# An eighth place for down weights, paid for with two of four gather buffers and one of two factor buffers

**Profiler page.** One profiled execution on the slowest core, in us unless ns is written; L12 is line 12 of the kernel. 1 busy time (PEld: TensorE's weight loads), 2 busy tenths in 40 slices (PEclk: granted clock), 3 DMA queues, 4 the chain that ended last, 5 costly groups with the idle time before them and its releaser, 6 DMA issues.

```text
span 787.8 us, 12170 instructions
## 1 busy us (share of the span) xinstructions
PE 694.5 (88%) x5003; PEld 532.7 (68%) x5003; DVE 318.0 (40%) x701; ACT 165.7 (21%) x323; POOL 123.9 (16%) x189
## 2 busy tenths in 40 slices
PE   2589999999999999999999999779999988788820
PEld 1289989879899889999997455555565554455500
DVE  2162232135688773322234765425232322211235
ACT  4062222221154442112110111111111111100001
POOL 2400000410006001000000100123333332222112
PEclk9989999999999999999999999769999999988975
DMA  9843546856143438421105972779999999999873
GB/s 293 331 160 140 215 174 267 324 215 222 54 133 118 151 105 331 169 69 67 55 27 177 415 294 87 255 291 400 415 414 413 411 413 417 416 414 416 356 302 151
DMA packets 40399, 198.48 MB, mean 252 GB/s; under 512 B 8174, under 2 KB 8358, under 8 KB 24720
## 3 DMA queue, kind: packets, MB, share of 16 engines
q1 hardware_dynamic: 31088, 175.42, 57.3%
q0 software_dynamic: 8352, 21.81, 8.0%
q10 hardware_dynamic: 904, 0.47, 0.3%
HBM read 188.54 MB, written 17.40 MB: 261 GB/s over the span
## 4 chain that ended last, share of the span: by engine, by line
PE 81%; DMA 6%; DVE 4%; issue 4%; ACT 2%; SPq 1%; POOL 1%; POOLq 0%; DVEq 0%
PE bank L1632 31%; PE bank L1878 16%; PE bank L1833 7%; PE bank L1900 7%; DMA arena<-in_w_in 5%; PE bank L1776 4%; PE bank L1871 2%; PE bank L1773 2%; PE bank L1570 2%; PE bank L1668 2%; PE bank L1731 1%; PE bank L1794 1%; PE bank L1895 1%; DMA arena<-y_scratch 1%; PE bank L1714 1%
## 5 line engine op out<-in xcount | busy, mean ns | idle before, releaser
L1632 PE MATMUL bank<-h_parts,w_parts 128*128 128x260 f32 x2160 | 273.4, 286 | 0.8 <-DVE w_parts L1068 0.6
L1632 PEld LDWEIGHTS bank<-h_parts,w_parts 128*128 128x128 f32 x2160 | 263.8, 189 | 9.9 <-issue 8.2
L1878 PE MATMUL bank<-arena,arena_b 128*64 128x256 f32 x704 | 89.8, 412 | 13.5 <-issue 9.1
L1068 DVE TENSOR_TENSOR w_parts<-arena,w_parts 128x1024 fp32r<-128x1024 f32 x46 | 56.2, 1222 | 71.3 <-ACT w_parts L897 71.1
L1878 PEld LDWEIGHTS bank<-arena,arena_b 128*64 128x64 f32 x704 | 57.6, 148 | 39.5 <-issue 12.3
L1422 DVE TENSOR_TENSOR arena_b<-bank,arena_b 128x128 f32<-128x128 f32 x32 | 9.3, 292 | 129.8 <-ACT arena_b L1000 129.7
L897 ACT ACTIVATE w_parts<-arena 128x1024 fp32r<-128x1024 f32 x46 | 48.4, 1052 | 55.9 <-DMA arena<-in_w_in 41.9
L829 POOL DMA_INDIRECT y_scratch<-arena_b x32 | 33.2, 1037 | 161.9 <-DVE arena_b L1447 154.4
L1833 PE MATMUL bank<-arena,arena_b 128*128 128x512 f32 x128 | 56.7, 597 | 0.0
L1878 PE MATMUL bank<-arena_b 128*64 128x256 f32 x320 | 40.1, 407 | 6.1 <-issue 5.3
L1900 PE MATMUL bank<-arena,arena_b 128*64 128x512 f32 x176 | 42.3, 593 | 0.8 <-DVE arena_b L1428 0.8
(11 more groups left out here) (301 smaller groups left out, 761.1 us busy)
## 6 DMA issues: line engine op xcount, KB each, us to landing
arena<-in_w_gate_up SPq DMA_DIRECT2D x44, 1024.0 KB, 29.1
arena<-in_w_in SPq DMA_DIRECT2D x46, 512.0 KB, 4.9
arena<-in_w_ada SPq DMA_DIRECT2D x22, 1024.0 KB, 7.2
arena<-in_w_down SPq DMA_DIRECT2D x20, 1024.0 KB
arena_b<-in_w_gate_up SPq DMA_DIRECT2D x20, 1024.0 KB
arena_b<-in_w_down SPq DMA_DIRECT2D x20, 512.0 KB
arena_b<-in_x_prompt SPq DMA_DIRECT2D x8, 512.0 KB, 7.8
arena_b<-q_scratch POOLq DMA_DIRECT2D x3, 1024.0 KB, 5.7
```

The costliest lines, as they stand in the source:

```text
L1068: dve.tensor_tensor(w_parts[:, n % 2, 1], ring[:, n % WRING], w_parts[:, n % 2, 0], ALU.subtract).then_inc(s_wlo, 1)
L1632: ins = pe.matmul(ps[s][:, 0:HALF], w_parts[:, n % 2, wp, k], h_parts[:, hp, k, s * HALF:(s + 1) * HALF], start=(k == 0 and hp == 1), stop ...
L1878: ins = pe.matmul(ps[2 + b][R * hh:R * hh + R, 0:2 * P], hTe[:, b, c * P + jj * R:c * P + jj * R + R], w_gu[slot][jj][:, c, :, hh * P:(hh ...
```

**Starting point.**

| what | value |
|---|---|
| median of 3 runs | 789.54 us (789.35 to 789.87) |
| profiled execution, its own time | 789.53 us |
| its span | 787.8 us |
| PE busy | 694.5 us, 88% of the span |
| DVE busy | 318.0 us, 40% |
| ACT busy | 165.7 us, 21% |
| POOL busy | 123.9 us, 16% |
| first turn of expert rows starts | 520.76 us |
| down matmuls of the first expert end | 535.95 us |
| down matmuls of expert 29 end | 744.94 us |
| from 540 to 634 us | PE busy 94.00 us, PEclk 1.00, DMA 414 GB/s |
| from 635 to 750 us | PE busy 95.34 of 115 us, PEclk 0.91, DMA 405 GB/s |

**Computes.**

```python
def _hier_moe(h, w_rg, b_rg, w_re, b_re, w_gate_e, w_up_e, w_down_e):
    ...
    top_v, top_i = lax.top_k(le_sel, TOP_K_IN_GROUP)
    w_top = jax.nn.softmax(top_v, axis=-1) * p_top
    ...
    a = jnp.einsum('btd,edf->btef', h, w_gate_e)
    b = jnp.einsum('btd,edf->btef', h, w_up_e)
    return jnp.einsum('btef,efd->btd', jax.nn.silu(a) * b * combine[..., None], w_down_e)
```

**Change tried.** The down ring gets an eighth place, in three parts, and its load for expert 7 is issued with that for expert 6, before the loop of loads. The room comes from `hg`, which falls from four buffers to two, from `factor`, which falls from two to one, and from a scratch tile of the overflow lists, which is now filled in two halves. GpSimd gathers two experts ahead instead of four. Four semaphores are merged into others, and the load of the last gain waits for one expert more.

```diff
-DSLOTS = 7
+DSLOTS = 8
 YB = 2
+HB = 2
...
+        dn_at.append([region("SPLIT", 3 * D, D), region("M", 3 * D + 512, 512), region("QK", 2 * D + 512, 512)])
...
-        hg = cube(region("SPLIT", 2 * D, 2 * D), EUN)
+        hg = cube(region("SPLIT", 2 * D, D), HB)
...
-        factor = cube(region("QK", 2 * D, D), 2)
+        factor = region("QK", 2 * D, 512)
...
             load_down(4, 4, 0)
-            for part in range(2):
-                load_down(6, 6, part)
+            for e in (6, 7):
+                for part in range(len(dn_at[e])):
+                    load_down(e, e, part)
...
+            sp.wait_ge(s_y, NE - 1)
             sp.dma_start(gfin_b, g_final.rearrange("(o d) -> o d", o=1).to_broadcast([P, D])).then_inc(s_xl, 16)
...
             def gather(e, j):
-                apart(s_t, e - EUN + 1)
+                apart(s_t, e - HB + 1)
                 ix = index_of(e, j, 0, gi, s_gx)
-                pool.indirect_dma_start(out=hg[:, j], out_offset=None, in_=h_d,
+                pool.indirect_dma_start(out=hg[:, j % HB], out_offset=None, in_=h_d,
...
-            for e in range(EUN):
+            for e in range(HB):
                 gather(e, e)
             for e in range(NE):
-                if e + EUN < NE:
-                    gather(e + EUN, e % EUN)
+                if e + HB < NE:
+                    gather(e + HB, (e + HB) % EUN)
                 scatter(e, e % EUN)
...
-                dve.tensor_scalar(factor[:, b], gate_h, slot_col[:, b, 0:1], slot_col[:, b, 1:2], ALU.mult, ALU.add
+                dve.tensor_scalar(factor, gate_h, slot_col[:, b, 0:1], slot_col[:, b, 1:2], ALU.mult, ALU.add
                                   ).then_inc(s_fct, 1)
...
                 for c in range(4):
-                    ins = pe.transpose(ps[b][:, c * P:(c + 1) * P], hg[:, j % EUN, c::4], idn)
+                    ins = pe.transpose(ps[b][:, c * P:(c + 1) * P], hg[:, j % HB, c::4], idn)
                 ins.then_inc(s_t, 1)
```

More of the change, by code:

```diff
@@ L197, in hybrid_step @@
         dn_at.append([region("QK", D, D), region("M", 7 * D, D)])
+        dn_at.append([region("SPLIT", 3 * D, D), region("M", 3 * D + 512, 512), region("QK", 2 * D + 512, 512)])
         w_gu = [[a.rearrange("p (c a f) -> p c a f", c=4, a=2) for a in both] for both in gu_at]
         w_dn = [[cube(a[0], FE)[:, hh] for hh in range(FE)] if len(a) == 1 else a for a in dn_at]
+        w_dn = [[[part[:, 512 * jj:512 * jj + 512] for jj in range(2)] for part in a[0:2]] for a in w_dn[0:7]]
+        w_dn.append([[dn_at[7][0][:, 512 * jj:512 * jj + 512] for jj in range(2)], dn_at[7][1:3]])
         h2T = cube(region("SPLIT", 22 * D, D), KD)
-        hg = cube(region("SPLIT", 2 * D, 2 * D), EUN)
+        hg = cube(region("SPLIT", 2 * D, D), HB)
         qk_work = 2 * AT * T - 2928
@@ L316, in hybrid_step @@
         ov_slot = oh_slot
-        owner_c = region("M", 3 * D + 512, OVER * NE).rearrange("p (o e) -> p o e", o=OVER)
+        owner_c = at_tile.rearrange("p t k e -> p (t k) e")[:, 0:OVER // 2]
         ps = [ctx.enter_context(nc.psum_tensor(f"bank{i}", [P, 512], F32)) for i in range(8)]
@@ L377, in hybrid_step @@
         s_sread = sem("s_sread")
-        s_neg = sem("s_neg")
         s_exp = sem("s_exp")
@@ L395, in hybrid_step @@
         s_smpv = sem("s_smpv")
-        s_own = sem("s_own")
         s_join = sem("s_join")
@@ L420, in hybrid_step @@
         s_ex = sem("s_ex")
-        s_exp2 = sem("s_exp2")
         s_ohw = sem("s_ohw")
@@ L573, in load_down @@
                 s1 = w_down[e] if isinstance(e, int) else w_down[bass.ds(e, 1)].rearrange("o p n -> (o p) n")
-                n = 2 * D // len(dn_at[slot])
-                sp.dma_start(dn_at[slot][part], s1[:, n * part:n * part + n]).then_inc(s_ed[slot], 16)
+                lo = sum(p.shape[-1] for p in dn_at[slot][0:part])
+                sp.dma_start(dn_at[slot][part], s1[:, lo:lo + dn_at[slot][part].shape[-1]]).then_inc(s_ed[slot], 16)
             for e in range(3):
@@ L963, in _ @@
                     if i == 0:
-                        act.wait_ge(s_neg, 1)
+                        act.wait_ge(s_high, 2)
                     for g, q, _, off, n in sheet_blocks(i % 4):
@@ L987, in _ @@
             act.wait_ge(s_ex, 1)
-            act.activation(ex, ex, ACT.Exp).then_inc(s_exp2, 1)
+            act.activation(ex, ex, ACT.Exp).then_inc(s_qexp, 1)
             def expert(e, j, last=None):
@@ L1180, in _ @@
                     dve.wait_ge(s_fold, 2)
-                    dve.tensor_scalar(negm, ps[7][:, 0:12 * H], -1.0, None, ALU.mult).then_inc(s_neg, 1)
+                    dve.tensor_scalar(negm, ps[7][:, 0:12 * H], -1.0, None, ALU.mult).then_inc(s_high, 1)
                 elif what == "samples":
@@ L1236, in _ @@
                                            ALU.mult))
-                    dve.tensor_reduce(o_own, o_all.rearrange("p b d -> p d b"), AX.X, ALU.add).then_inc(s_own, 1)
+                    dve.tensor_reduce(o_own, o_all.rearrange("p b d -> p d b"), AX.X, ALU.add).then_inc(s_self, 1)
                 elif what == "join_s":
@@ L1358, in _ @@
             dve.tensor_scalar(per_slot[:, 1, 0:NE], ps[4][:, 0:NE], 2.0 * TP - SKIP - 0.5, None, ALU.is_gt)
-            dve.wait_ge(s_exp2, 1)
+            dve.wait_ge(s_qexp, 2)
             link(dve.tensor_reduce(ptop, ex[:, 0:20].rearrange("p (t g) -> p t g", t=5), AX.X, ALU.add))
@@ L1402, in extra_lists @@
             def extra_lists():
-                link(dve.tensor_tensor(owner_c[0:1], upto[0:1].unsqueeze(1).to_broadcast([1, OVER, NE]),
-                                       iota_e[0:1, 0:OVER].unsqueeze(2).to_broadcast([1, OVER, NE]), ALU.is_le))
-                link(dve.tensor_reduce(owner_f[0:1], owner_c[0:1], AX.X, ALU.add))
+                for o in (0, OVER // 2):
+                    some = slice(o, o + OVER // 2)
+                    link(dve.tensor_tensor(owner_c[0:1], upto[0:1].unsqueeze(1).to_broadcast([1, OVER // 2, NE]),
+                                           iota_e[0:1, some].unsqueeze(2).to_broadcast([1, OVER // 2, NE]), ALU.is_le))
+                    link(dve.tensor_reduce(owner_f[0:1, some], owner_c[0:1], AX.X, ALU.add))
                 link(dve.tensor_scalar(owner_f[0:1], owner_f[0:1], float(NE - 1), None, ALU.min))
@@ L1446, in down_of @@
                     dve.wait_ge(s_sc[0], landed)
-                dve.scalar_tensor_tensor(out=ys[:, j % YB], in0=ps[5 + b][:], scalar=slot_col[:, b, 2:3], in1=factor[:, b],
+                dve.scalar_tensor_tensor(out=ys[:, j % YB], in0=ps[5 + b][:], scalar=slot_col[:, b, 2:3], in1=factor,
                                          op0=ALU.mult, op1=ALU.mult).then_inc(s_ye, 1)
@@ L1692, in _ @@
                     if g == 0:
-                        pe.wait_ge(s_neg, 1)
+                        pe.wait_ge(s_high, 2)
                     for h in range(H):
@@ L1747, in _ @@
                 elif what == "join_s":
-                    pe.wait_ge(s_own, 1)
-                    pe.wait_ge(s_self, 1)
+                    pe.wait_ge(s_self, 2)
                     for c in range(2):
@@ L1900, in down_part @@
                     ins = pe.matmul(ps[5 + b][R * jj:R * jj + R], actT[:, b, hh * R:hh * R + R],
-                                    w_dn[slot][hh][:, 512 * jj:512 * jj + 512], start=(hh == 0), stop=(hh == 1),
+                                    w_dn[slot][hh][jj], start=(hh == 0), stop=(hh == 1),
                                     skip_group_check=True)
```

**Estimate beforehand.** TensorE was to stall for each late gather: 6.06 + 6.85 + 2.05 + 0.6 + 0.7 = 16.3 us a turn, 29 turns 473 us against 209, +264, less little for the early load: about 1050 us, range 985 to 1110.

**After the run.** The kernel now needs 35.5% more time.

The changed kernel takes 1069.92 us (median of 4 runs, 1066.99 to 1071.85) against 789.44 us before (median of 4): a ratio of 1.3553, 95% interval 1.353 to 1.3576. The profiled execution took 1069.22 us, its span is 1067.4 us, 279.6 us more than before.

What follows compares the result with a forecast made beforehand.

Steps and rivals of the forecast that it cites:

- The sum, a turn of the loop of experts: Stage of experts: 6.06 + 6.85 + 2.05 + 0.6 + 0.7 = 16.3 us a turn, paid by experts 3 to 31.
- 6.06 of work at full clock: TensorE in the stage of experts: one expert without a break takes 6.06 us, turns at 587.05 and 593.11.
- 7.55 of stall: TensorE before each turn of gathered rows: 6.85 us waiting for the gather plus 0.7 for weights in flight.
- 0.7 of that for weights in flight: Gather's landing in each turn of the loop: weights in flight may add, as an estimate, 0.7 us.
- 2.65 for the clock: TensorE after each stall: gate and up matmuls +2.05 us at a lower clock, the turn about 0.6 more.
- The flight of 2.83 us: Gather on GpSimd: issued at 589.96 for 1.02 us, then 2.83 us of flight, rows landing at 593.8 at the earliest.
- the 6.85 forecast without weights: TensorE's turn of gathered rows: moves from 587.05 to about 593.9, a stall of 6.85 us for each expert.
- 2.05: Gate and up matmuls after a stall: 5.65 us instead of 3.60, taken as a lower clock's price, +2.05.
- The base: Loop of experts in the kernel before: the table's 209 us, against 29 x 16.3 = 473 us forecast, +264.
- The early load: Eighth down place: one more load of 1.05 MB starts ahead, 2.5 us at most; 787 us if gathers landed in time.
- one `factor` buffer instead of two costs nothing: VectorE's product: a single factor buffer costs nothing, since VectorE works in order.

**Why the prediction was right, and which terms were mis-sized.**

**The cause.** GpSimd works through its list in order (the scatter at 725.07 us, the gather behind it at 726.39). Behind the scatter, which waits for the expert that TensorE has just finished, it now gathers the rows that TensorE needs next, no longer those of two experts later. So product, scatter, gather and flight, which had run beside the matmuls, stand between two experts, 29 times: TensorE waited 252.8 us for gathers in all, where it had waited 4.2. The proof is a pair of runs: the kernel before with nothing changed but gathers two experts ahead instead of four took 1062.59 us, with four buffers; the changed kernel with gathers four ahead again took 788.41 us, with two. The buffers that were given away were not needed: a buffer is free as soon as its rows are turned, 0.6 us into an expert (a turn of 0.64 us from 587.05), ahead of the point at which GpSimd comes to the gather four experts on (589.96). What cost 280 us is that the lead of the gathers, the number of experts by which they run ahead, was cut together with the buffers.

**That the kernel would be slower, at about 1050 us,** because TensorE would stand still for the gather in every turn: 1069.92 was measured, within the range of 985 to 1110, and TensorE did wait for it in every turn. The mechanism was read from the trace before: the turn of one expert's rows (their transposes on TensorE) started at 587.05 us, the gather that would become due at that moment only at 589.96.

**The sum, a turn of the loop of experts.** Forecast were 16.3 us: 6.06 of work at full clock, 7.55 of stall (0.7 of that for weights in flight) and 2.65 for the clock. Measured were (1024.04 - 535.55) / 29 = 16.84 us, 6.06 + 8.58 + 2.2. That the sum came so close is in part luck, as its errors stand against each other:

- The stall, 7.55 forecast, was 248.7 us / 29 = 8.58. Two steps of it were off. The flight of 2.83 us was laid behind the whole issue of 1.02 us, though the trace counts it from the issue's start; almost undisturbed, a gather lands 2.7 to 3.3 us after that start, so 3.85 was about 1.1 too long. And the 0.7 us for weights in flight was far too little: the median landing was 6.2 us. With the weight loads cut to an eighth it was 2.8 us, the stall 166.7 / 29 = 5.75 us, 1.1 less than the 6.85 forecast without weights, and the kernel took 984.58 us, so the weights cost 2.8 us of stall in a turn (3.4 by the medians of the landing) and 85 us in all. They meet because both start from one event: an expert that ends frees places, and the loads for them run at 346 GB/s just while the gather flies. The Trainium skill (DMA: Bandwidth & Descriptors, section SWDGE vs HWDGE vs iDMA) says that the descriptors written by GpSimd and those of the sync engine's DMAs feed different internal queues of the same DMA engines, which serve them in turn; the landings of 2.8 and 6.2 us fit that, but no run here looks into the queues.
- The clock, 2.65 us forecast, cost 2.2: the busy time of gate and up was 149.3 / 29 = 5.15 us instead of 3.67 (+1.5, where 2.05 had been taken), the turn of the rows took 1.13 instead of 0.48. In a stall of 9.60 us TensorE fell from 2.4 to 1.2 GHz, and the first 3 us behind it ran at 0.50 of full speed. The Trainium skill (TensorE: Matmul & The Clock Gate, section HAM oscillation) describes a loop that waits for a DMA in every turn and starts each turn throttled; the trace agrees, with that 0.50 and a mean granted clock of 0.70 from 540 to 1020 us.

**The base.** The 209 us for 29 experts in the kernel before were right: against the 488.5 us of the changed kernel they make +279.5, and 280.5 were measured for the whole kernel. (The table before names 520.76 us as the first turn of expert rows; that is the second expert's, the first began at 519.40. And the change merges three semaphores, not four. Neither bears on the times.)

**The early load, at most 2.5 us to be won:** with gathers four experts ahead again the change is worth 1.3 us (ratio 0.9982, interval 0.9972 to 0.9991). The load does fill transfer time that had been idle (297 instead of 222 GB/s from 504 to 520 us); why only half of it comes out at the end, and whether the 1.3 us are the load's at all, was not settled. That one `factor` buffer instead of two costs nothing agrees with that run, where only one is left.

**What stays open.** The price of the lower clock is read from lengths of rows; no run took the lower clock away and left the stall.

**What to carry to other kernels.**

The number of buffers and the lead of a prefetch are two things: how far ahead a load is issued is set by its place in the issuing engine's list, and by what stands ahead of it there, as much as by when a buffer is free. Before a buffer is given up, follow one load in the trace: when is it issued, which wait of its own queue stands ahead of it, when does it land, when is it used; where the buffer is free before the issuing engine comes to the load, keep the order and give up the buffer. A lead that has vanished costs more than the flight of the load: a turn grew from 6.06 us at full clock to 16.84, and the flight was 5.8 of these 10.8 us on average; the rest was the product, the scatter and the issue ahead of it, and the lower clock behind the stall. With gathers four, three and two experts ahead and the same two buffers the kernel took 788, 842 and 1070 us.

**What the runs showed of the hardware that was not expected.**

A gather of 256 KB (128 rows of 512 float32) landed 2.7 to 3.3 us after the start of its issue when little else moved: so did the last four of the changed kernel, where the core moved 18 GB/s from 966 to 1024 us. Its median over all gathers was 6.2 us, at most 7.3, with weight loads in flight. With gathers four experts ahead and two buffers the core moved 404 to 407 GB/s, the median was 7.2 us and TensorE waited only 4.5 us for gathers in all. The landing when little else moved comes close to a rule of the Trainium skill (DMA: Bandwidth & Descriptors, section Anatomy of one DMA, SWDGE path), about 2.0 us and the bytes at 436 GB/s, which gives an estimate of 2.6 us. The weights in flight make the rest: with the loads cut to an eighth the median was 2.8 us.
